# Prompt attention by head tiles in a two-layer hybrid decoder step

## What was changed

Query and key of a head stand in one tile of 128 rows: 64 without rotation, 32 rotary, and 32 rotary with their halves exchanged, multiplied by ones, cosines and sines (odd heads have the order turned round). So the rotation of the query is one multiplication, and a score is one product of 128 rows. Keys per head (`kt`) are made from the latent by `uk`, the rotary rows are copied by GpSimd. The absorbed query is kept for the sample rows only. The values (`vt`) are made by token before the weighted sum, in steps 0 to 3; a weighted sum is made for two heads side by side, block by block, and it is the output already. The scale goes into the query, the maximum is taken with its sign changed. The state products have eight buffers in place of four and stand in steps 0, 1, 2, 4 and 6; the offsets begin two steps later. The first half of the output weights is loaded after the first pages.

```diff
+STATE_STEPS = (0, 1, 2, 4, 6)
+INTER_STEP = STATE_STEPS[-1] + 1
-DP_STEPS = [TT + 1 + d + d // 12 for d in range(CH)]
+DP_STEPS = [INTER_STEP + 1 + d + d // 12 for d in range(CH)]
...
+    c[:, C_EVEN:C_EVEN + T] = np.concatenate([np.ones((NOPE, T)), co[0:ROPE], si[0:ROPE]])
+    c[:, C_ODD:C_ODD + T] = np.concatenate([si[0:ROPE], co[0:ROPE], np.ones((NOPE, T))])
+    c[:, C_SEL:C_SEL + P] = i[:, None] % ROPE == i[None, :] % ROPE
...
-    if s > ahead and (s - ahead) % 4 == 0:
-        yield ("pv", (s - ahead) // 4 - 1)
+    if s > ahead and (s - ahead) % 8 == 0:
+        yield ("pv", (s - ahead) // 8 - 1)
...
-        gmsk = [cut(re, 4352, 512), cut(re, 4864, 512), cut(rg, 5760, 512), cut(rg, 6272, 512)]
+        gmsk = [cut(rb, 2048 + 512 * k, 512) for k in range(4)] + \
+            [cut(rg, 5760, 512), cut(rg, 6272, 512), cut(rf, 3900, 512), cut(rf, 4412, 512)]
...
+        def key_rows(eng, copy, L, p):
+            bk, key = take(eng, L, ("kn", p)), ("kn", p)
+            copy(kt[0:NOPE, 2 * p, :], bk[0:NOPE, :])
+            give(copy(kt[NOPE:P, 2 * p + 1, :], bk[NOPE:P, :]), key)
...
 # SyncE
-                sp.dma_start(wout[0], wo_rows[:, :, 0:512]).then_inc(wout_in[0], 16)
                 take(sp, L, ("inter", 2))
...
+                    if p == 0:
+                        sp.dma_start(wout[0], wo_rows[:, :, 0:512]).then_inc(wout_in[0], 16)
...
 # GpSimd
+                    for hd in range(e, HEADS, 2):
+                        last = nc.gpsimd.tensor_copy(kt[rows, hd, :], kpeT[rows, 0:SEQ])
+                    last.then_inc(S["kt_ready"], 1)
...
 # ScalarE
-                        for j in range(4):
-                            for h, cols in enumerate(halves):
-                                bk = take(act, L, ("q", j, h))
-                                give(copy(qn[:, j, cols], bk[:, 0:HALF]), ("q", j, h))
                         gates(L, 1)
                         decay(L, 1)
-                        for hd in (0, 2):
-                            for h in range(2):
-                                absorbed_query(act, copy, L, hd, h)
+                        key_rows(act, copy, L, 0)
                         input_scale(L, 1)
-                        for hd in (4, 6):
-                            for h in range(2):
-                                absorbed_query(act, copy, L, hd, h)
+                        key_rows(act, copy, L, 2)
...
 # VectorE
-                        for g in range(2):
+                        for hd in range(HEADS):
                             for h, cols in enumerate(halves):
-                                rope_add(L, ("pe", g, h), ("rot", g, h), h, cols, qpe[:, g, cols], "qpe_ready")
+                                bk = take(dve, L, ("q", hd, h))
+                                give(V.scalar_tensor_tensor(qt[:, hd, cols], bk[:, 0:HALF], SCALE,
+                                                            turn_by[hd % 2][:, cols], ALU.mult, ALU.mult),
+                                     ("q", hd, h))
                         log_decay(1)
...
-                        for hd in range(1, HEADS, 2):
-                            for h in range(2):
-                                absorbed_query(dve, V.tensor_copy, L, hd, h)
-                            if hd == 3:
-                                one_less(1)
-                                scan(1)
+                        key_rows(dve, V.tensor_copy, L, 1)
+                        one_less(1)
+                        scan(1)
+                        key_rows(dve, V.tensor_copy, L, 3)
                         gelu_out(1)
...
-                        link(V.tensor_reduce(sm[:, 70 + b2:71 + b2], bk[:, 0:n], AX_X, ALU.max))
-                        V.tensor_scalar(sm[:, 72 + b2:73 + b2], sm[:, 70 + b2:71 + b2], -SCALE, None, ALU.mult) \
+                        V.tensor_reduce(sm[:, 72 + b2:73 + b2], bk[:, 0:n], AX_X, ALU.max, negate=True) \
                             .then_inc(S["max_ready"], 1)
...
 # TensorE
+                        for p in range(4):
+                            bk = begin(pe, L, ("kn", p))
+                            done(mm(bk[:, :], uk[:, p * P:(p + 1) * P], ckvT[:, 0:SEQ], start=True, stop=True), ("kn", p))
...
                 def state_products(t):
                     r = rows_of(t)
                     bk = begin(pe, L, ("delta", t))
+                    pe.wait_ge(S["gmsk_ready"], 4 * TT * L + 4 * t + 4)
                     for h in range(GH):
-                        pe.wait_ge(S["gmsk_ready"], 4 * TT * L + 4 * t + h + 1)
-                        ins = mm(bk[32 * h:32 * h + 32, :], ktok[:r, t, 32 * h:32 * h + 32], gmsk[h][:r, :],
-                                 start=True, stop=True)
-                        if h < 3:
-                            ins.then_inc(S["gmsk_used"], 1)
+                        ins = mm(bk[32 * h:32 * h + 32, :], ktok[:r, t, 32 * h:32 * h + 32],
+                                 gmsk[(4 * t + h) % 8][:r, :], start=True, stop=True)
                     done(ins, ("delta", t))
...
+                def value_rows(t):
+                    bk = begin(pe, L, ("v", t))
+                    done(mm(bk[:, :], ckvT[:, t * P:(t + 1) * P], uv, start=True, stop=True), ("v", t))
...
-                            n, q, g = (i + 1) * P, slice(i * P, (i + 1) * P), slice(32 * (hd % 4), 32 * (hd % 4) + 32)
-                            mm(bk[:, 0:n], qa[:, hd, q], ckvT[:, 0:n], start=True, stop=False)
-                            mm(bk[:, 0:n], qpe[g, hd // 4, q], kpeT[g, 0:n], start=False, stop=False)
+                            n = (i + 1) * P
+                            mm(bk[:, 0:n], qt[:, hd, i * P:n], kt[:, hd, 0:n], start=True, stop=False)
                             ins = mm(bk[:, i * P:n], idb, mask[:, M_CAUSAL:M_CAUSAL + P], start=False, stop=True)
...
-                            for j in range(4):
-                                ins = mm(bk[:, j * P:SEQ], ctok[:, j, :], pT[:, hd % 2, j, j * P:SEQ],
-                                         start=j == 0, stop=j == 3, skip_group_check=True)
+                            for i in range(4):
+                                for j in range(i + 1):
+                                    for n in (2 * hd, 2 * hd + 1):
+                                        ins = mm(bk[VH * (n % 2):VH * (n % 2 + 1), i * P:(i + 1) * P],
+                                                 vt[:, j, n * VH:(n + 1) * VH], pT[n % 3][:, i * (i + 1) // 2 + j, :],
+                                                 start=j == 0, stop=j == i)
...
-                for jj in range(4):
-                    bk = begin(pe, L, ("uv", jj))
-                    for hh in range(2):
-                        hd = 2 * jj + hh
-                        after(pe, L, ("pv", hd))
-                        ins = mm(bk[64 * hh:64 * hh + 64, :], uv[:, hd * VH:(hd + 1) * VH], qa[:, hd, :],
-                                 start=True, stop=True)
-                    done(ins, ("uv", jj))
```

More of the change, by code:

```diff
@@ L182, in psum_plan @@
                  "values": [("sp", p, k) for k in range(3)] + [("sv", p)], "turn": [("svt", p)]}[kind]
-    keys += [("uv", jj) for jj in range(4)] + [("uvs",)]
+    keys += [("uvs",)]
     keys += [("osum", k, h) for k in range(3) for h in range(2)]
@@ L295, in hybrid_step @@
         svs = cut(rf, 3600, 2, P)
+        uk = cut(rg, 10816, HEADS * NOPE)
         outC = gtmp
@@ L596, in _ @@
                 pool.dma_start(o["ckv"][L], ckvT).then_inc(S["ckv_out"], 16)
-                pool.wait_ge(S["kpe_ready"], 2 * (L + 1))
+                for h in range(2):
+                    after(pool, L, ("kr", h))
+                for e in range(2):
+                    rows = slice(NOPE * (1 - e), NOPE * (2 - e))
+                    if L + e > 0:
+                        pool.wait_ge(S["kt_ready"], 2 * L + e)
+                    for hd in range(e, HEADS, 2):
+                        last = nc.gpsimd.tensor_copy(kt[rows, hd, :], kpeT[rows, 0:SEQ])
+                    last.then_inc(S["kt_ready"], 1)
+                pool.wait_ge(S["kt_ready"], 2 * (L + 1))
                 pool.dma_start(o["kpe"][L], kpeT[0:ROPE, :]).then_inc(S["kpe_out"], 16)
@@ L617, in _ @@
                         after(pool, L, ("vtok", t // 2))
[L618 to L623, removed]
+                    if h == 0 and t >= 2:
+                        take(pool, L, ("delta", t - 2))
                     nc.gpsimd.tensor_tensor(
-                        gmsk[n % 4][:r, :].rearrange("p (c e) -> p c e", c=8),
+                        gmsk[n % 8][:r, :].rearrange("p (c e) -> p c e", c=8),
                         vtok[:r, t, h * GDV:(h + 1) * GDV].unsqueeze(1).to_broadcast([r, 8, GDV]),
@@ L808, in _ @@
                               *[(("kvsum", h), rsq[:, 1, cols], P, "lnexp") for h, cols in enumerate(halves)])
[L810 to L813, removed]
+                        for h, cols in enumerate(halves):
+                            bk = take(act, L, ("kr", h))
```

(98 more changed lines are left out.)

148 lines of the change are left out of this document (55 added, 93 removed).

## The computation

```python
q = (rmsnorm(c_q, q_norm_g) @ w_uq).reshape(B, S, 8, 64 + 32)
q_nope, q_pe = q[..., :64], rope(q[..., 64:], pos)
q_abs = einsum('bshn,rhn->bshr', q_nope, w_uk)          # r: latent of 128
ckv, kpe = rmsnorm(c_kv, kv_norm_g), rope(k_pe, pos)    # the sample group puts its cached pages before these
s = (einsum('bqhr,bkr->bhqk', q_abs, ckv) + einsum('bqhr,bkr->bhqk', q_pe, kpe)) * 96 ** -0.5   # causal
o_lat = einsum('bhqk,bkr->bqhr', softmax(s), ckv)
out_b = einsum('bshr,rhv->bshv', o_lat, w_uv)           # 64 values per head
```

## The kernel as it stood

| | |
|---|---|
| median of 3 runs | 1659.18 us |
| the profiled execution's own time | 1662.03 us |
| its span | 1660.2 us |
| mean granted TensorE clock | 0.903 |
| TensorE matmul busy | 1339.0 us (81%) |
| VectorE busy | 578.1 us (35%) |
| ScalarE busy | 372.9 us (22%) |
| GpSimd busy | 306.2 us (18%) |

### Profiler output for the unedited kernel

How to read it: one execution, slowest core, us unless ns; L and a number is a source line. 1 busy time by engine, 2 the same in 40 slices (tenths; PEclk the granted TensorE clock), 3 DMA queues, 4 the chain that set the end, 5 groups by cost and what they waited for, 6 DMA issues and landing times.

```text
span 1660.2 us, 21714 instructions
## 1 busy us (share of the span) xinstructions
PE 1339.0 (81%) x7043; PEld 780.1 (47%) x7044; DVE 578.1 (35%) x1551; ACT 372.9 (22%) x859; POOL 306.2 (18%) x713
## 2 busy tenths in 40 slices
PE   5989989868984788888499899886799377788881
PEld 4767545424463344444277664543345344344440
DVE  2272687321134111111525537851112511111115
ACT  4242123423110111111314312352402011011112
POOL 0000510000001333333100034100000033333340
PEclk9999999878975999999799899998798599999996
DMA  5210120442074898996531012024114779978744
GB/s 203 90 35 26 59 77 1 140 140 89 13 284 170 342 395 349 407 407 269 180 106 60 23 54 85 1 77 159 57 76 163 291 282 408 380 297 344 293 185 177
DMA packets 98613, 298.52 MB, mean 180 GB/s; under 512 B 13198, under 2 KB 29934, under 8 KB 98162
## 3 DMA queue, kind: packets, MB, share of 16 engines
q1 hardware_dynamic: 85138, 272.62, 43.7%
q0 software_dynamic: 13408, 25.04, 4.1%
HBM read 289.37 MB, written 27.09 MB: 191 GB/s over the span
## 4 chain that ended last, share of the span: by engine, by line
PE 55%; DMA 21%; DVE 12%; issue 6%; ACT 4%; POOL 2%; SPq 1%; POOLq 1%; DVEq 0%; ACTq 0%
DMA ra<-h_rows,slot_now 18%; PE bank L1546 14%; PE bank L1810 9%; PE bank L1868 5%; PE bank L1879 3%; PE bank L1850 3%; PE bank L1755 2%; PE bank L1744 2%; PE bank L1572 2%; PE bank L1743 2%; PE bank L1823 2%; PE bank L1637 1%; PE bank L1687 1%; PE bank L1691 1%; DVE x L1488 1%
## 5 line engine op out<-in xcount | busy, mean ns | idle before, releaser
L1546 PE MATMUL bank<-ra,rb 128*128 128x288 f32 (+1 forms) x896 | 227.0, 416 | 1.9 <-ACT ra L720 1.9
L1546 PEld LDWEIGHTS bank<-ra,rb 128*128 128x128 f32 (+1 forms) x896 | 171.4, 193 | 53.7 <-issue 2.8
L1481 DVE COPY rb<-bank 128x512 f32<-128x512 f32 x71 | 49.1, 691 | 214.9 <-DMA y_rows<-rb,home_now 158.5
L974 ACT ACTIVATE rb<-bank 128x128 f32<-128x128 f32 x71 | 19.7, 277 | 416.4 <-PE bank L1868 416.4
L1850 PE MATMUL bank<-cst,ra 128*128 128x128 f32 x292 | 49.3, 293 | 74.9 <-DMA ra<-h_rows,slot_now 74.8
L1868 PE MATMUL bank<-rg,rb 128*64 128x256 f32 x768 | 92.2, 395 | 8.0 <-issue 5.0
L1475 DVE TENSOR_TENSOR rb<-rb,bank 128x128 f32<-128x128 f32 x71 | 20.4, 288 | 203.4 <-ACT rb L974 203.4
L1879 PE MATMUL bank<-re,rb 128*64 128x512 f32 x296 | 78.7, 657 | 14.2 <-DVE rb L1477 14.2
L1868 PE MATMUL bank<-re,rb 128*64 128x256 f32 x736 | 84.4, 382 | 2.6 <-issue 1.0
L681 POOL DMA_INDIRECT ra<-h_rows,slot_now x73 | 77.0, 1055 | 39.7 <-issue 39.7
L1868 PEld LDWEIGHTS bank<-rg,rb 128*64 128x64 f32 x768 | 56.5, 142 | 52.6 <-issue 28.3
(11 more groups left out here) (355 smaller groups left out, 2152.8 us busy)
## 6 DMA issues: line engine op xcount, KB each, us to landing
rg<-in_w_moe SPq DMA_DIRECT2D x24, 2048.0 KB, 11.0
re<-in_w_moe SPq DMA_DIRECT2D x20, 2048.0 KB, 12.0
re<-in_w_moe SPq DMA_DIRECT2D x30, 1024.0 KB, 14.4
rg<-in_cache SPq DMA_DIRECT2D x128, 192.0 KB, 3.5
rg<-in_w_moe SPq DMA_DIRECT2D x24, 1024.0 KB, 13.6
rf<-in_w_moe SPq DMA_DIRECT2D x10, 2048.0 KB, 12.1
ra<-in_w_moe SPq DMA_DIRECT2D x10, 2048.0 KB, 13.0
rb<-in_win SPq DMA_DIRECT2D x28, 512.0 KB, 3.6
```

The costliest lines, as they stand in the source:

```text
L1481: V.tensor_copy(ysb, bank[5][:, :]).then_inc(S["y_ready"], 1)
L1546: ins = mm(bk[:mrows, 0:HALF], win[:, n % 4, k, :mrows], hT[:, k, cols], start=k == 0, stop=k == KT - 1)
```

## Timing with the edit

The changed kernel takes 1616.2 us (median of four runs, 1615.30 to 1618.57) against 1659.87 us for the kernel before (median, now of four runs). Timed a second time on another occasion, with its own runs of the kernel before beside it, the ratio was 0.9707 (0.9665 to 0.9750). One run of the kernel before fell into a slower state of the chip (1756.49 us, granted clock 0.792) and is left out of the ratios. The change makes the kernel 2.8% faster; 1605 us was forecast, with a range of 1578 to 1630.

The account below looks back on a forecast made before the run. In the mixer, TensorE was read as holding most of the chain, with VectorE between. Terms 8 + 12 + 6 + 3.6 + 4 - 7 gave 27 us per layer, 54 in all: 1659 to 1605 us, range 1578 to 1630.

Parts of the forecast that it names:

- gap in the projections: Projection stage, 110 to 129 us of layer one: TensorE's wait for VectorE's last absorbed-query copy and the selections go; 8 us per layer.
- second score product: Attention: 26.2 us busy goes, 17 us of it on the chain; part turns into waiting for VectorE, leaving 12 us per layer.
- 6 + 4 - 7 = 3: Attention loop, us per layer: weighted sums 6, shorter VectorE step and unbroken state products 4, less 7 for added values.
- that VectorE would set the pace: Attention, 240 to 270 us: VectorE is busy 24.82 of 30 us, so part of the score product's 17 us becomes waiting.
- Weighted sums: Attention: two heads side by side, 22.6 us become about 11.5 us of TensorE's time; 6 us gained on the chain.
- state products: Attention loop: unbroken state products, together with one short VectorE operation less per step, give perhaps 4 us per layer.
- values by token: First steps of the attention loop: four full products of 512 columns are added, costing some 7 us per layer.
- one VectorE operation less per step: Attention loop: one short operation less, together with unbroken state products, gives perhaps 4 us per layer.
- the GLA sums' move by two steps: Attention loop: GLA sums begin two steps later, taken as hidden, with no time in the sum.
- value products at the end: End of the layer: the 3.58 us of value products go, counted as 3.6 us per layer.
- The strongest way to be slower: Crowded first steps, later GLA and page loads, less TensorE clock outweigh the savings: about 1670 us; chance of slower 0.03.
- crowded first steps: Start of the attention loop: part of the slower case, lengthening each layer's end, with about 1670 us for the whole case.

## Looking back

### Why the prediction was right, and where it was not

The forecast was 1605 us, 54 us less, with a range of 1578 to 1630. Measured were 1616.2 us, 0.9718 of the time before, about 44 us less. The direction and the place, TensorE's path in the mixer of each layer, were right. That the time came within 11 us is partly luck: the gains up to the end of the attention loop were forecast some 8 us per layer too small, and a loss of 9 to 11 us per layer behind it stood among the risks but not in the sum.

| us per layer | forecast | measured, layer 1 | layer 2 |
|---|---|---|---|
| gap in the projections, and the projections behind it | 8 | 14.2 | 14.2 |
| second score product (by putting it back) | 12 | 9.1 | 9.1 |
| rest of the loop, to the second sample group's scores | 6 + 4 - 7 = 3 | 10.5 | 6.9 |
| from there to the output projection | 3.6 | -11.1 | -9.1 |
| projections before the gap | 0 | -1.1 | -1.4 |
| sum | 26.6 | 21.6 | 19.6 |

The measured numbers are differences of start times in the traces; the third row is what is left of the loop's gain (19.6 and 16.0 us) without the second row. The end of the loop is where the second sample group's scores start, in the first layer before and after the change:

```profile
333.57 1.36 PE L1687 MATMUL bank<-rg,re 128*64 128x512 f32 x4
301.71 1.04 PE L1653 MATMUL bank<-rg,re 128*64 128x512 f32 x4
```

**The main cause of the gain is two things on TensorE's path, and they make up the net gain.** One is the gap between the query products and the remaining projections: TensorE no longer waits there for copies of the absorbed query that stood behind the RG-LRU branch's arithmetic and scan. The gap shrank from 19.0 to 6.9 us in each layer; of the 12.1 us, 6.8 were waiting and 5.3 work of TensorE. Holding TensorE there until VectorE's scan is done, and changing nothing else, cost 25.5 us. The other is the second product of every prompt score; putting it back with zeros cost 18.4 us. Both together cost 44.3 us and brought the kernel to 0.9978 of the kernel before (0.9948 to 1.0009). What else the change gains, it loses again behind the loop.

**The gap, forecast at 8 us per layer: mis-sized.** It gave 12.1 us, and about 2 more as the projections behind it ran at a higher granted clock (1.00 against 0.96; 48.3 in place of 50.4 us). The forecast counted 10 us for gates, decay and four key products; they took 6.9. It named a copy of VectorE as what TensorE waited for; the longer of the two waits, 4.97 against 1.53 us, was for a copy of ScalarE that stood behind the same RG-LRU work.

**The second score product, forecast at 12 us per layer: mis-sized the other way.** With 27.1 us of TensorE's time in it, it is worth 9 us per layer. The reason given, that VectorE would set the pace, held: in the offset steps of GLA (one offset per step of the loop) VectorE is busy 56.6 of 60.4 us after the change (54.7 of 63.4 before), and waits 1.1 us for scores where it waited 5.7 us. With the product put back it waits 5.5 us again.

**Weighted sums, state products, values by token and one VectorE operation less per step: near the forecast in TensorE's time, worth more in the loop than forecast, and nearly nothing at the end.** The weighted sums cover 12.69 us against 22.62 (11.5 was estimated), the state products 6.19 against 12.22, the added values 4.20 where 7 were counted. The forecast gave these parts 3 us per layer in the loop; the traces leave 10.5 and 6.9 us for them, and with TensorE held in the gap and the second product put back, both at once, the loop was still 12.0 and 11.0 us shorter than before. Yet that kernel as a whole was only about 3 us faster than before, inside the noise, since its stretch behind the loop was 9.5 and 10.9 us longer, with the wait for pages still in it. No run took out one of these parts alone.

**The step that failed is that gains reach the end of the layer, past the loads behind the end of GLA.** The forecast took the GLA sums' move by two steps as hidden, counted 3.6 us for the value products at the end, and put the page loads at nothing in its sum. From the end of GLA to the output projection the kernel took 97.0 us before and 96.6 after, in the second layer 95.4 and 94.5. The parts of it, from the traces of the first layer:

| behind the end of GLA, us | before | after | after, page numbers read early |
|---|---|---|---|
| rest of the loop, to the second sample group's scores | 32.3 | 20.8 | 20.7 |
| to the end of the second group | 14.1 | 25.3 | 13.8 |
| to the last group's scores (its pages) | 12.6 | 13.0 | 12.6 |
| to the output projection | 38.0 | 37.4 | 37.2 |

The rest of the loop is 11.5 us shorter (GLA now ends two steps nearer to the loop's end, which is part of it), and the time from there to the end of the second group is 11.2 us longer. SyncE's string of work begins at the end of GLA in both kernels. In the kernel after it is 16 loads issued for the second group (8.9 us), 16 page numbers read for the third (8.9 us), 16 loads issued (7.5 us), 4.4 us until the last has landed. Before, the third group's loads were issued even later behind the end of GLA, when the first group's values had freed the buffer, and the loop was long enough to cover them. Now TensorE waits 4.68 us for the third group's pages and then works at half the clock. SyncE's part of the chain of waits, kernel after, 290 to 312 us, first a reading and then an issue:

```profile
290.04 0.28 SPq L485
290.34 0.15 SPq L485
...
298.57 0.15 SPq L485
...
298.98 0.33 SPq L492
...
306.19 0.33 SPq L492
306.70 4.37 DMA rg<-in_cache
```

Reading the third group's page numbers before the end of GLA took this away: 1599.05 us, 0.9584 of the kernel before (0.9557 to 0.9610), with 84.2 us behind GLA in place of 96.6. The same edit in the kernel before gave 0.9992 (0.9977 to 1.0007). So about 18 us beside the 44 that came were lost in a string of small readings and loads that had been hidden. That is more than the 11 us by which the forecast time was too low, so the other terms taken together were too small, not too large, as the table shows.

Of the value products' 3.6 us most was lost too, by the traces: the sums for the norms that follow them take 10.8 us after the change and 8.4 before, at a granted clock of 0.66 for the last 37 us where it was 0.76. No run tested this piece by itself.

**The strongest way to be slower** was named as crowded first steps, GLA two steps later, later page loads, and less clock. Its page loads and its clock were real (0.82 granted before, 0.65 after, behind GLA; 0.72 with the page numbers read early) and cost about 18 us; the crowded first steps were not, since the loop up to the end of GLA got 8.1 and 5.9 us shorter. How much of the loss is due to the GLA steps' new place alone was not tried.

### What to carry to other kernels

A product taken off the busiest engine is worth what the next engine leaves of it: 27.1 us of TensorE's time were worth 9 where VectorE was already busy 86% of the offset steps. The cheapest gain here was an engine's wait for a copy that stood behind another engine's long unrelated work; look for such a wait before counting products. When a stage in front of a string of loads gets shorter, ask where the string begins and how long it is from there; here the place of 16 register readings in it, with the bytes unchanged, decided 18 us. And when putting back two parts of a change brings the old time back, the rest need not be worthless: here it saved 11 us per layer in one stretch and lost 10 in the next.

### What the runs showed of the hardware

- SyncE takes as long to read 16 page numbers into registers as to issue 16 loads: 8.9 us from 290.0 to 298.9 us, against 8.9 us from 281.1 us on for the issues. Nothing else of that engine shows in between, so 17.9 us pass from the first issue for one group of 3 MB to the first issue for the next (281.1 to 299.0 us).
- A product with 32 rows, in one accumulation with a product of 128 rows, took TensorE as long as that one: the second score product averaged 489 ns an instruction and the first 481 ns before the change, over the same columns; with zeros put back it averaged 504 ns against 486.
- A wait of 4.68 us cost 11.6 us: behind it the scores took 8.6 us in place of 4.7, and the transposes and products of the same group, about 3 us longer, ran at the lower of the two clock levels (1.97 us against 1.05 for the same four instructions).
